# Four dense token tiles in one pass over v, two tiles with looked-up activations and fetched v rows, two fetched throughout

## What was changed

Four tiles (0 to 3) stay dense in both stages, so `combine` makes one pass over `v` with four tiles in all eight PSUM banks. Tiles 4 and 5 keep the dense activations, have no gate matrix, and in `combine` look up each chosen activation (128 single numbers by an indirect DMA) and fetch its row of `v`. Tiles 6 and 7 are both fetched in `activate_and_select`. That stage's loops are unrolled after a plan made ahead (`selection_plan`), the ring of fetched rows has six buffers there and eight in `combine`, ScalarE makes the gated one-hot rows by a square and a relu, and the gate matrix is stored in blocks of 32 tokens. The core of the diff:

```diff
+BOTH = 4
+LOOKED = DENSE - BOTH
+TB = BOTH * P
+CHOICES = (6, 0, 7, 1, 2, 3, 4, 5)
...
+    for g in range(BOTH * GROUPS):
+        groups[10 + g * 113 // (BOTH * GROUPS)].append(g)
+    units, taken = 2 * GATHERED * SEL, 0
+    span = [8.3 + 1.02 * len(groups[c]) for c in range(NK)]
+    other = [1.3 + 3.4 * len(parts[c]) + 0.75 * len(groups[c]) for c in range(NK)]
+    share = (sum(other) + 1.32 * units) / sum(span)
+    for c in range(NK):
+        fit = int((sum(span[:c + 1]) * share - sum(other[:c + 1])) / 1.32)
+        upto = units if c == NK - 1 else min(units, max(fit, taken)) if c >= 5 else 0
+        rows[c] = list(range(taken, upto))
+        taken = upto
-    R = 4
+    R = 6
...
+            for n in range(2 * UNITS):
+                if n < UNITS:
+                    g, k, table = n // SEL, n % SEL, io["u_rows"]
+                else:
+                    g, k, table = n % GATHERED, (n - UNITS) // GATHERED, io["v_rows"]
+                if n < UNITS and k == 0:
+                    gp.wait_ge(step, BEFORE[CHOICES.index(DENSE + g) + 1])
...
+                for i in range(GT):
+                    t = g % GROUPS * GT + i
+                    nc.scalar.activation(apart[:, g % 2, i], iota[:], ACT.Square, bias=neg_t[:, b, 0, t:t + 1]).then_inc(apart_done, 1)
...
+                for i in range(GT):
+                    t = g % GROUPS * GT + i
+                    act.wait_ge(apart_done, g * GT + i + 1)
+                    nc.scalar.activation(one1[:, g % 2, i], apart[:, g % 2, i], ACT.Relu, scale=neg_t[:, b, 2, t:t + 1],
+                                         bias=sel_t[:, b, 2, t:t + 1]).then_inc(one_done, 1)
...
+            for c in range(NK):
+                if c + AHEAD < NK:
+                    high(c + AHEAD)
+                for g in groups[c - 1] if c >= 1 else ():
+                    evict(g)
+                for g in groups[c + 1] if c + 1 < NK else ():
+                    gated_rows(g)
+                for g in range(GATHERED):
+                    if SEL * (g + 1) - 1 in rows[c - 1]:
+                        activated(g)
...
+            for c in range(NK):
+                for d in turn[c - 1] if c >= 1 else ():
+                    turned_in(d)
+                for g in groups[c + 1] if c + 1 < NK else ():
+                    plain_rows(g)
+                first = len(rows[c]) // 2
+                for n in rows[c][:1]:
+                    unit(n)
+                if c + AHEAD < NK:
+                    low(c + AHEAD)
+                for n in rows[c][1:first]:
+                    unit(n)
+                for n, j in parts[c]:
+                    part(n, j)
+                for n in rows[c][max(first, 1):]:
+                    unit(n)
...
-    PASSES = 2
+    R = 8
+    BANKS = 2 * BOTH
+    PER_LOAD = 8
+    LOADS = NK // PER_LOAD
+    SPANS = TB // SPAN
+    UNITS = LOOKED * SEL
+    BATCH = 16
+    BATCHES = UNITS // BATCH
+    PHASES = 4
+    FIRST = 3
...
+        row_chunks = NK - FIRST
+        units_upto = [0 if c < FIRST else UNITS * (c - FIRST + 1) // row_chunks for c in range(NK)]
...
+            def look_up(b):
+                for n in range(b * BATCH, (b + 1) * BATCH):
+                    t, k = n % LOOKED, n // LOOKED
+                    gp.indirect_dma_start(out=looked[:, t, k:k + 1], out_offset=None, in_=table,
+                                          in_offset=bass.IndirectOffsetOnAxis(ap=keep.place[:, t, k:k + 1], axis=0)).then_inc(look_in[b % PHASES], 16)
+            def fetch(b):
+                for n in range(b * BATCH, (b + 1) * BATCH):
+                    t, k = n % LOOKED, n // LOOKED
+                    if n >= R:
+                        gp.wait_ge(used, n - R + 1)
+                    gp.indirect_dma_start(out=row[:, n % R], out_offset=None, in_=io["v_rows"],
+                                          in_offset=bass.IndirectOffsetOnAxis(ap=keep.expert[:, GATHERED + t, k:k + 1], axis=0)).then_inc(row_in[n % R], 16)
+            look_up(0)
+            look_up(1)
+            for b in range(BATCHES):
+                fetch(b)
+                if b + 2 < BATCHES:
+                    look_up(b + 2)
...
+                here = range(taken, units_upto[c])
+                taken = units_upto[c]
+                for n in here[:1]:
+                    unit(n)
+                dve.wait_ge(wa_hi_done, c + 1)
+                nc.vector.tensor_tensor(wa_lo[:, s], a[:, s], wa_hi[:, s].bitcast(F32), ALU.subtract).then_inc(wa_lo_done, 1)
+                for n in here[1:]:
+                    unit(n)
...
+                for i in range(BOTH):
                     for n in range(2):
                         end = product3(...)
...
+            pe.wait_ge(used, UNITS)
+            tokens = ((y_out[:, 0], y_out[:, 1], y_out[:, 2], keep.y[:, 0]), (y_out[:, 3], y[:, 0], y[:, 1], keep.y[:, 1]))
             for k in range(KD):
+                for j in range(2):
+                    n = 2 * k + j
+                    if n >= BANKS:
+                        pe.wait_ge(out_done, n - BANKS + 1)
+                    for i in range(4):
+                        last = nc.tensor.transpose(ps_y[:, n % BANKS, i * P:(i + 1) * P], tokens[j][i][:, k * P:(k + 1) * P], ident[:])
+                    last.then_inc(turned, 1)
```

More of the change, by code:

```diff
@@ L1298, in _ @@
             sp.wait_ge(kept, UNITS)
-            for first, end, turn in ((DENSE, DENSE + 1, 0), (0, DENSE, 1), (DENSE + 1, TT, DENSE + 1)):
-                sp.dma_start(io["best_scr"][:, turn:turn + end - first], all_best[:, first:end]).then_inc(chosen_stored, 16)
-                sp.dma_start(io["place_scr"][:, turn:turn + end - first], all_place[:, first:end]).then_inc(chosen_stored, 16)
+            for n, tile in enumerate(CHOICES):
+                sp.dma_start(io["best_scr"][:, n], all_best[:, tile]).then_inc(chosen_stored, 16)
+                sp.dma_start(io["place_scr"][:, n], all_place[:, tile]).then_inc(chosen_stored, 16)
             sp.wait_ge(stored, 16 * KD)
             sp.wait_ge(tok_stored, 16 * GATHERED)
-            sp.wait_ge(chosen_stored, 96)
+            sp.wait_ge(chosen_stored, 32 * TT)
         @block.scalar
@@ L1485, with selection_plan @@
 CAND = WHOLE * TOPK + (TOPK - WHOLE) * CUT
-STEPS = 19
 PARTS = 8
-def activate_and_select(nc, io, keep):
[L1494 to L1502, removed]
-    R = 4
+SPAN = 32
+GT = 4
+GROUPS = P // GT
+STEPS = [18 if tile < BOTH else 21 if tile < DENSE else 19 for tile in CHOICES]
+BEFORE = [sum(STEPS[:n]) for n in range(TT + 1)]
+DENSE_CHOICES = [CHOICES.index(tile) for tile in range(BOTH)]
+def selection_plan():
+    parts, turn, groups, rows = ([[] for _ in range(NK)] for _ in range(4))
+    begin = {0: (0, 2), 1: (4, 2), 2: (10, 1), 3: (20, 0.5), 4: (44, 0.5), 5: (72, 0.5), 6: (92, 0.5), 7: (108, 0.5)}
+    ends = {}
+    for n, (first, rate) in begin.items():
+        for j in range(PARTS):
+            c = first + int(j / rate)
+            parts[c].append((n, j))
+            ends[n] = c
+    for d, n in enumerate(DENSE_CHOICES):
+        turn[ends[n] + 1].append(d)
+    for g in range(BOTH * GROUPS):
[9 more added lines that the diff above has]
+        taken = upto
+    return parts, turn, groups, rows, ends
+def activate_and_select(nc, io, keep):
+    R = 6
     AHEAD = 2
@@ L1506, in activate_and_select @@
     W = TD // 2
[L1507 to L1511, removed]
+    UNITS = GATHERED * SEL
+    parts, turn, groups, rows, ends = selection_plan()
+    chunk_of = {g: c for c in range(NK) for g in groups[c]}
+    blocks = BOTH * P // SPAN
+    PER_BLOCK = SPAN // GT
     with ExitStack() as ctx:
@@ L1582, in _ @@
[L1582 to L1612, removed]
+            sp.dma_start(lane[:], io["lane"]).then_inc(consts_in, 16)
@@ new lines, in _ @@
+            chosen_load(0)
+            u_load(0)
+            u_load(1)
+            for g in range(GATHERED):
+                sp.dma_start(tok[:, g], io["tok_scr"][g]).then_inc(tok_in, 16)
+            u_load(2)
+            u_load(3)
+            for c in range(NK):
+                if c + 4 < NK:
+                    u_load(c + 4)
+                for b in range(blocks):
+                    if chunk_of[PER_BLOCK * b + PER_BLOCK - 1] == c - 1:
+                        gates_out(b)
+                sp.wait_ge(act_done, c + 1)
+                sp.dma_start(io["act_scr"][c], a[:, c % 2]).then_inc(a_stored[c % 2], 16)
+                for n in range(1, TT):
+                    if ends[n - 1] == c:
+                        chosen_load(n)
@@ L1614, in _ @@
+            for b in range(2):
+                sp.wait_ge(a_stored[b], 16 * (NK // 2))
+                sp.wait_ge(g_stored[b], 16 * (blocks // 2))
         @block.gpsimd
         def _(gp):
-            gp.wait_ge(step, STEPS)
-            for n in range(2 * SEL):
+            for n in range(2 * UNITS):
[5 more added lines that the diff above has]
+                    gp.wait_ge(step, BEFORE[CHOICES.index(DENSE + g) + 1])
@@ L1645, in exponent @@
```

(317 more changed lines are left out.)

477 lines of the change are left out of this document (172 added, 305 removed).

## The computation

```python
q = (h @ w_q).reshape(B, S, 8, 2, 128)
s = jnp.einsum('bshpd,hpkd->bshpk', q, keys)
top_s, top_i = lax.top_k(s, 16)
cand_s = (top_s[..., 0, :, None] + top_s[..., 1, None, :]).reshape(B, S, 8, 256)
cand_i = (top_i[..., 0, :, None] * 128 + top_i[..., 1, None, :]).reshape(B, S, 8, 256)
best_s, pos = lax.top_k(cand_s, 16)
expert = jnp.take_along_axis(cand_i, pos, axis=-1)
gate = jax.nn.softmax(best_s, axis=-1)
# for each chunk of tokens: hc its rows, ec its experts, gc its gates
act = jax.nn.gelu(jnp.einsum('td,thkd->thk', hc, u[ec]))
y = jnp.einsum('thk,thkd->td', gc * act, v[ec])
x = x + gate2 * y
```

## Baseline

| | us |
|---|---|
| median of 3 timed runs (3873.61 to 3875.75) | 3874.95 |
| span of the profiled execution | 3878.8 |
| TensorE busy in it | 3642.9 |
| VectorE busy | 2626.6 |
| ScalarE busy | 1271.2 |
| GpSimd busy | 611.8 |
| HBM traffic | 679 MB read, 130 MB written |

### One profiled run, no edit

The page is one execution under the profiler, slowest core; times in us unless marked ns, Lnnn a source line. Parts: engine busy times, 40 slices in busy tenths (PEclk is TensorE's granted clock), DMA queues, the critical chain, the costliest instruction groups (busy, mean ns, idle before and its releaser), DMA issues. The chain is left out here.

```text
span 3878.8 us, 57008 instructions
## 1 busy us (share of the span) xinstructions
PE 3642.9 (94%) x20360; PEld 3195.4 (82%) x20360; DVE 2626.6 (68%) x5328; ACT 1271.2 (33%) x1760; POOL 611.8 (16%) x516
## 2 busy tenths in 40 slices
PE   5899999799599896999999999999899999999999
PEld 2777777687487796999999999999878888878887
DVE  5134443488533786577878888888588888878887
ACT  3133343377311311222322232323233333333332
POOL 0000000000000000222232323132122222332221
PEclk8999999899799998999999999999999999999999
DMA  7311110111333112667777869595899999999997
GB/s 281 136 61 59 49 56 28 52 58 38 123 117 126 54 51 78 207 214 234 264 261 237 285 211 306 190 333 166 278 387 352 354 353 355 323 378 353 353 353 255
DMA packets 372666, 811.48 MB, mean 209 GB/s; under 512 B 30704, under 2 KB 207728, under 8 KB 369008
## 3 DMA queue, kind: packets, MB, share of 16 engines
q1 hardware_dynamic: 298736, 540.29, 39.8%
q0 software_dynamic: 73728, 268.47, 20.0%
HBM read 679.14 MB, written 129.50 MB: 208 GB/s over the span
## 5 line engine op out<-in xcount | busy, mean ns | idle before, releaser
L80 PE MATMUL s_ps_a<-back_dense_hi,s_u_hi 128*128 128x384 f32 x2048 | 703.2, 343 | 30.4 <-DVE s_u_lo L1683 30.4
L82 PE MATMUL s_ps_a<-back_dense_hi,s_u_lo 128*128 128x384 f32 x2048 | 686.2, 335 | 0.0
L81 PE MATMUL s_ps_a<-back_dense_lo,s_u_hi 128*128 128x384 f32 x2048 | 685.8, 335 | 0.0
L80 PE MATMUL c_ps_y<-c_v_hi,c_wa_hi 128*128 128x512 f32 x1536 | 601.1, 391 | 28.0 <-DVE c_wa_lo L2039 27.7
L81 PE MATMUL c_ps_y<-c_v_lo,c_wa_hi 128*128 128x512 f32 x1536 | 599.8, 391 | 0.0
L82 PE MATMUL c_ps_y<-c_v_hi,c_wa_lo 128*128 128x512 f32 x1536 | 599.6, 390 | 0.0
L2005 ACT ACTIVATE c_v_hi<-c_v_raw 128x1024 fp32r<-128x1024 f32 x256 | 271.5, 1060 | 633.3 <-PE c_ps_y L82 585.5
L1620 POOL DMA_INDIRECT s_row<-in_u_rows,back_expert x128 | 159.6, 1247 | 2004.2 <-DVE back_expert L1785 1582.7
L2037 DVE TENSOR_TENSOR c_v_lo<-c_v_raw,c_v_hi 128x1024 fp32r<-128x1024 f32 x256 | 313.4, 1224 | 181.8 <-ACT c_v_hi L2005 180.2
L80 PEld LDWEIGHTS s_ps_a<-back_dense_hi,s_u_hi 128*128 128x128 f32 x2048 | 386.1, 189 | 30.5 <-DVE s_u_lo L1683 30.5
L81 PEld LDWEIGHTS s_ps_a<-back_dense_lo,s_u_hi 128*128 128x128 f32 x2048 | 386.2, 189 | 0.0
(11 more groups left out here) (331 smaller groups left out, 6723.9 us busy)
## 6 DMA issues: line engine op xcount, KB each, us to landing
c_v_raw<-in_v SPq DMA_DIRECT2D x256, 512.0 KB
s_u_raw<-in_u SPq DMA_DIRECT2D x128, 512.0 KB
act_scratch<-s_a SPq DMA_DIRECT2D x128, 384.0 KB
gm_scratch<-s_gm SPq DMA_DIRECT2D x48, 1024.0 KB
c_a<-act_scratch SPq DMA_DIRECT2D x256, 192.0 KB
c_g<-gm_scratch SPq DMA_DIRECT2D x256, 192.0 KB
a_w<-in_w_ada SPq DMA_DIRECT2D x24, 1024.0 KB, 7.5
gate_scratch<-at_gate SPq DMA_DIRECT2D x32, 256.0 KB, 2.0
```

What stands on the lines that cost most here:

```text
L80: nc.tensor.matmul(out, w_hi, x_hi, start=first, stop=False)
L81: nc.tensor.matmul(out, w_hi, x_lo, start=False, stop=False)
L82: return nc.tensor.matmul(out, w_lo, x_hi, start=False, stop=last)
```

## Forecast, written ahead of the run

Combining was taken as DMA-bound, activation as three nearly equal engines overlapping imperfectly. 1524 + 1235 + 15 + 770 + 22 = 3566 us of span, timed runs 4 us lower: about 3560 us, range 3480 to 3660 us.

## Timing with the edit

The kernel now needs 4.6% less time.

The kernel took 3698.89 us (median of 4 runs, 3689.44 to 3704.32) against 3875.35 us before: a ratio of 0.9542, 95% interval 0.9527 to 0.9557. That is faster, as forecast, but 139 us above the 3560 us predicted and outside the range of 3480 to 3660 us. The profiled execution took 3689.44 us, its span is 3687.6 us.

A forecast was written before the change was run, and what follows sets the result against it.

The forecast's parts named there:

- Direction and mechanism of the gain: Whole kernel: faster with chance 0.97, combining shrinking from 2 x 3 token tiles per chunk of v to 4.
- TensorE's need in the combining stage: Combining stage: two thirds of the matmuls remain, 1068.5 x 2/3 = 712 us for TensorE.
- So DMA becomes the longest: Combining stage: DMA at 758 us exceeds TensorE's 712 and VectorE's 681; with 256 small look-ups on top, 770 us.
- VectorE (681 us): Combining stage: row additions, one low part and two 512-wide operations take 5.3 us per chunk, 681 us in all.
- The DMA term: Combining stage: 268 MB of v, activations, gates and 256 fetched rows at 354 GB/s take 758 us.
- The rival that was named: Combining stage: look-ups hold DMA queues like 128-row fetches, 1140 us; kernel about 3940 us; chance of slower 0.02.
- The activation stage: Activation stage: TensorE 1192 us, VectorE about 1100, DMA 1185 for 420 MB; imperfect overlap, so 1235 us.
- Between the stages and the ending: Around the combining stage: 15 us before it and 22 us of ending, with twice as many results to turn and store.

## Afterwards

### Why the prediction missed

The main cause of the measured outcome: the single pass over `v` saves a third of the combining matmuls, but the stage is then set by GpSimd, which issues 512 indirect DMAs in it at 1.70 us each. With the 256 look-ups left out the stage took 709 us instead of 883 and the kernel 3522.85 instead of 3698.89 us.

- Direction and mechanism of the gain: right. TensorE's need in the combining stage was put at two thirds of 1068.5 us, 712 us; where TensorE became the limit again it took 709 us.
- The step that failed: "So DMA becomes the longest", the combining stage priced as the largest of TensorE (712 us), VectorE (681 us) and the DMA traffic (758 us). GpSimd was not in that comparison at all. In the combining stage before it issued one row fetch per chunk of half the tokens, 98 in 400 us at 1.01 us; the change asks for four indirect DMAs per chunk, with 5.6 us of TensorE's work in a chunk. With 0.94 us and the 0.30 us gap that is 635 us, still under TensorE's 712; the other 238 us come almost wholly from VectorE. GpSimd's instructions grow from 0.94 to a mean of 1.40 us when they meet VectorE operations with two inputs in SBUF. With VectorE's two subtractions for the low parts left out and ScalarE writing copies in their place, the mean fell to 1.16 us and the kernel to 3591.83 us; with VectorE's three tensor_tensor operations per chunk written in another two-input form the mean stayed at 1.39 us and the kernel at 3692.73 us.
- Why the price of a fetch in the combining stage before misled: those 98 fetches, each released by a row operation, began on the mean with only 0.21 us of VectorE's next two-input operation left, and took 1.01 us. It was their place in VectorE's order that made them cheap, not that they waited for a buffer: with the look-ups left out GpSimd again waited 268.9 us for row buffers, the fetches mostly began 0.33 us or more before the end of a two-input operation, and took 1.62 us. The kernel before had a dearer row too, in its activation stage, and GpSimd's 0.30 us gap stood in its timeline:

```profile
L1620 POOL DMA_INDIRECT s_row<-in_v,back_expert x128 | 171.7, 1342 | 413.1 <-DVE back_y L1810 398.4
...
1983.93 0.94 POOL L1620 DMA_INDIRECT s_row<-in_u_rows,back_expert  x1 [0.30 <-issue]
```

By these rows an estimate of 512 x (1.34 + 0.30) = 840 us could have been made, which is above all three terms that were compared.

- The page "SBUF — State Buffer" of the Trainium skill, section "Who interferes with whom", says that a VectorE instruction with two SBUF inputs contends with a GpSimd instruction that reads SBUF, and that the port pair they share is an exclusive lock. The timelines agree for GpSimd's side: beginning with the subtraction for the low part of the gated activations (0.68 us), a look-up or fetch mostly takes 1.49 us, that is 0.68 us and 0.8 us of its own. VectorE's side does not show it, as its row additions kept their 1.28 us beside a running indirect DMA. The same section of the Trainium skill tells of a probe in which tensor_tensor did not stall a DMA; for the indirect DMAs here the measurement decides: it did, from 0.94 to 1.49 us.
- The DMA term was wrong too, and hid the miss: 354 GB/s was read as a ceiling because the DMA share stood at 0.99, but it was only what that stage asked for. Without the look-ups, which carry 0.13 MB in all, 391 GB/s flowed in a window in which TensorE was idle for 0.7 of 500 us, and the stage took 709 us, so the 758 us did not exist as a floor.
- The rival that was named, a look-up that holds the DMA queues like a row fetch and takes the kernel to 3940 us, did not happen: the DMA share is 0.81 in the stage. A look-up costs GpSimd's time, not the queues'.
- The activation stage: right in size, 1230.1 us for 1235, although twice as many fetched rows pass through it. TensorE was busy for 1199 us of it (1192 predicted), and 339 GB/s flowed, 417 MB (420 predicted).
- Between the stages and the ending: 32 and 16 us for 15 and 22. The gap is TensorE's wait for the first low part, behind the first chunk of `v` (one wait of 27 us for that transfer). That the 2 MB of gates asked for ahead of it is the reason was not tested.
- Bursts of sixteen look-ups are not the limit: with look-ups and fetches issued one by one the kernel was 44 us faster, and GpSimd was still without a pause, at 674 us of busy time for 716.

### What to carry to other kernels

When a change multiplies small indirect DMAs, price GpSimd like any other engine: instructions x (duration + gap). The duration depends on where in VectorE's order they begin, so take it from several stretches and not from the one in which they happen to fall well (1.01 us in one stage of the kernel before, 1.34 us in another). Count VectorE's two-input operations in the same stretch as time taken from GpSimd. A DMA share of 0.99 beside a TensorE that is never idle may be a demand and no ceiling.

### What the runs showed of the hardware

- An indirect DMA costs GpSimd 0.94 us and a gap of 0.30 us whether it moves 128 single numbers (512 bytes) or 128 rows of 4 KB (0.5 MB): the minima are 0.940 and 0.933 us.
- Two-input VectorE operations, tensor_tensor and scalar_tensor_tensor alike, stretched it to 1.40 us on the mean and to 2.66 us at most in the combining stage. It ends 0.81 us after the operation under which it began: so it was, to within 0.02 us, for 409 of the 426 indirect DMAs of the kernel before that began inside such an operation with more than 0.1 us of it left. A one-input tensor_reduce with 1.1 us left did not stretch it (0.93 to 0.94 us, 11 fetches).
- With look-ups left out the DMA engines moved 391 GB/s over 500 us at a share of 1.02, more than the 354 GB/s of the stage before at a share of 0.99.
